# Hybrid decoder layer on one core: output projection and second MLP product with activations stationary and weights moving

**Profile.** The page is one execution under the profiler, slowest core; times in us unless marked ns, Lnnn a source line. Parts: engine busy times, 40 slices in busy tenths (PEclk is TensorE's granted clock), DMA queues, the critical chain, the costliest instruction groups (busy, mean ns, idle before and its releaser), DMA issues.

```text
span 1407.7 us, 21376 instructions
## 1 busy us (share of the span) xinstructions
PE 1375.2 (98%) x8613; PEld 1342.1 (95%) x8613; DVE 553.7 (39%) x1005; ACT 453.7 (32%) x874; POOL 161.7 (11%) x192
## 2 busy tenths in 40 slices
PE   6999999999999999999999999999999999999996
PEld 5989999999999999989999999999999999999985
DVE  5367642222222263884323323323223233232367
ACT  6355533111111253454133042140330421412423
POOL 3001582000000014430000000000000000000054
PEclk9999999999999999999999999999999999999997
DMA  9100001111111122220111111111111111111103
GB/s 306 41 31 31 16 31 36 45 46 46 45 46 46 45 91 75 75 83 1 45 46 46 45 45 45 45 45 45 45 45 45 45 45 45 45 45 40 51 0 127
DMA packets 28788, 74.56 MB, mean 53 GB/s; under 512 B 2722, under 2 KB 12088, under 8 KB 28703
## 3 DMA queue, kind: packets, MB, share of 16 engines
q1 hardware_dynamic: 19207, 65.84, 14.2%
q10 hardware_dynamic: 8400, 4.46, 1.2%
q0 software_dynamic: 1120, 3.39, 0.7%
HBM read 68.85 MB, written 5.92 MB: 53 GB/s over the span
## 4 chain that ended last, share of the span: by engine, by line
PE 91%; DVE 4%; DMA 2%; ACT 1%; issue 1%; POOL 0%; SPq 0%; ACTq 0%; POOLq 0%; DVEq 0%
PE ps L1232 29%; PE ps L1233 28%; PE ps L1234 28%; PE ps L1251 3%; DVE acc L1195 1%; PE ps L1383 1%; DMA xre<-in_x_prompt 1%; DVE hh L1200 1%; DMA raw<-in_weights 1%; DVE rsy L1084 1%; PE ps L1437 1%; DMA xre_s<-in_x_sample 0%; PE ps L1344 0%; DVE acc L1137 0%; DVE xn L1064 0%
## 5 line engine op out<-in xcount | busy, mean ns | idle before, releaser
L1232 PE MATMUL ps<-xn,wr 128*128 128x384 f32 (+1 forms) x1344 | 443.1, 330 | 2.1 <-issue 1.5
L1233 PE MATMUL ps<-xn,wr 128*128 128x384 f32 (+1 forms) x1344 | 440.4, 328 | 0.0
L1234 PE MATMUL ps<-xn,wr 128*128 128x384 f32 (+1 forms) x1344 | 440.0, 327 | 0.0
L1232 PEld LDWEIGHTS ps<-xn,wr 128*128 128x128 f32 x1344 | 253.3, 188 | 5.6 <-issue 3.3
L1233 PEld LDWEIGHTS ps<-xn,wr 128*128 128x128 f32 x1344 | 253.3, 188 | 0.0
L1234 PEld LDWEIGHTS ps<-xn,wr 128*128 128x128 f32 x1344 | 253.2, 188 | 0.0
L1232 PE MATMUL ps<-ff,wr 128*128 128x384 f32 (+2 forms) x720 | 237.6, 330 | 0.0
L1233 PE MATMUL ps<-ff,wr 128*128 128x384 f32 (+2 forms) x720 | 236.6, 329 | 0.0
L1234 PE MATMUL ps<-ff,wr 128*128 128x384 f32 (+2 forms) x720 | 236.2, 328 | 0.0
L1120 DVE TENSOR_TENSOR ff<-sqa,ff 128x384 fp32r<-128x384 f32 (+1 forms) x96 | 51.5, 537 | 267.3 <-ACT ff L792 267.0
L1137 DVE TENSOR_TENSOR acc<-acc,ps 128x384 f32<-128x384 f32 (+2 forms) x168 | 88.6, 530 | 167.5 <-PE ps L1234 166.7
(11 more groups left out here) (213 smaller groups left out, 1576.2 us busy)
## 6 DMA issues: line engine op xcount, KB each, us to landing
raw<-in_weights SPq DMA_DIRECT2D x106, 512.0 KB, 3.4
xrow<-in_x_prompt SPq DMA_DIRECT2D x8, 512.0 KB, 10.8
xre<-in_x_prompt ACTq DMA_DIRECT2D x8, 512.0 KB, 5.9
out_y_prompt<-yrow SPq DMA_DIRECT2D x8, 512.0 KB, 2.6
bias_rev<-bias_by_distance POOLq DMA_DIRECT2D x1, 1024.0 KB, 10.8
gbc<-in_norm_pre_mix SPq DMA_DIRECT2D x1, 512.0 KB, 5.8
vcache<-in_cache_v_win POOLq DMA_DIRECT2D x1, 512.0 KB, 9.1
kcache<-in_cache_k_win SPq DMA_DIRECT2D x1, 512.0 KB, 11.7
```

What stands on the lines that cost most here:

```text
L1232: pe.matmul(out, wh, rh, start=(i == 0), stop=False)
L1233: pe.matmul(out, wh, rl, start=False, stop=False)
L1234: mm = pe.matmul(out, wl, rh, start=False, stop=(i == last))
```

**Starting point.**

| | us |
|---|---|
| median of three runs (1408.2 to 1413.29) | 1408.28 |
| the profiled execution, its time | 1409.46 |
| its span, first to last instruction | 1407.7 |
| PE busy | 1375.2 |
| DVE busy | 553.7 |
| ACT busy | 453.7 |
| POOL busy | 161.7 |

**Task.**

```python
# 1024 prompt rows and 8 x 8 sample rows of width 1024; d_ff is 4096
def finish_layer(x, attn_o, pool_z, ga, gp, ...):
    a = attn_o @ w_attn_up
    p = pool_z @ w_pool_up
    m = jax.nn.sigmoid(ga) * a + jax.nn.sigmoid(gp) * p
    h = x + rms_norm(m @ w_out, g_post_mix)
    f = jnp.square(jax.nn.relu(rms_norm(h, g_pre_mlp) @ w_mlp_up)) @ w_mlp_down
    return h + rms_norm(f, g_post_mlp)
```

**Patch.** In the output projection and in product 2 of the MLP the operands trade places: 128 rows of activations are the stationary operand, and the weights move, 512 columns in a matmul. The result of a tile is 128 rows by 1024 columns in two banks of PSUM, rows on partitions. With that:

- `row_products` has six matmuls for each 128 features of a tile (three products of parts by two halves); the sample's 64 high and 64 low rows stand side by side in one stationary operand (`sample_products`, four matmuls), and a matmul by `fold` adds the halves at the end (`sample_sum`).
- A norm's sum runs along the free axis: ACT squares and sums in one instruction, the root and the reciprocal are one column wide. POOL's additions, the matmuls by ones and the transposes of `x` and of the output are gone. The first norm's result is turned by PE, nine tiles (`n_turn`), for product 1, which stays as it was.
- `x` is loaded as rows, and the sum `h` goes to memory (`residual_rows`) and comes back during the last block's second product (`hb`); all of these transfers are issued by POOL.
- The four weight units of a block's product 2 all stand in `dn`, filled while product 1 runs. In each block the tiles of product 2 run in the order 0 to 8, the sample rows last. In the last block DVE follows each tile with its norm, its residual sum, and SP with its store.

The diff, cut to its core:

```diff
-        xre = at("xre", [P, KD, ROWS], XN)
-        xw = at("xw", [P, 2, 2, D], XN, f32r)
+        xs = at("xs", [P, KD, 2, SROWS], R24 + KD * 2 * D * 4, f32r)
+        dn = at("dn", [P, FB, 2, D], R16, f32r)
+        ff = at("ff", [P, FB, 2 * ROWS], R24, f32r)
+        acc = at("acc", [P, NBLK, D], R32)
...
+            gain(g2, 42, 1)
+            gain(g3, 50, 2)
+            pool.wait_ge(m_lo, 2 * NC_)
+            gain(g1, 34, 0)
+            x_row(0)
+            x_row(1)
+            for r in range(RT):
+                pool.wait_ge(h_r, r + 1)
+                pool.dma_start(h_dram[r, lanes(r), :], h[lanes(r), r % 3, :]).then_inc(h_out[r % 3], 16)
+                if r + 2 < RT:
+                    x_row(r + 2)
...
+            for r in ORDER:
+                pool.dma_start(hb[lanes(r), r, :], h_dram[r, lanes(r), :]).then_inc(hb_in[r], 16)
...
+            def product_root(r):
+                act.wait_ge(done, G_E + r + 1)
+                act.activation(two(junk[q, :]), ps[q, pair(r), :], ACT.Square, accum_out=rstat[q, 0, r:r + 1]).then_inc(e_sq, 1)
+                act.wait_ge(e_sq, r + 1)
+                act.activation(rstat[q, 1, r:r + 1], rstat[q, 0, r:r + 1], ACT.Sqrt, bias=eps[q], scale=1.0 / D)\
+                    .then_inc(e_sd, 1)
...
+            def gained(r):
+                dve.wait_ge(e_sq, r + 1)
+                dve.tensor_tensor(two(h[q, r % 3, :]), ps[q, pair(r), :], two(g1[q, :]), ALU.mult)
+                dve.wait_ge(e_sd, r + 1)
+                dve.reciprocal(rstat[q, 1, r:r + 1], rstat[q, 1, r:r + 1]).then_inc(e_free, 1)
+                dve.wait_ge(xr_in[r % 2], 16 * (r // 2 + 1))
+                dve.scalar_tensor_tensor(out=h[q, r % 3, :], in0=h[q, r % 3, :], scalar=rstat[q, 1, r:r + 1],
+                                         in1=xr[q, r % 2, :], op0=ALU.mult, op1=ALU.add).then_inc(h_r, 1)
...
+            dve.wait_ge(g_bc[2], 16)
+            for p in range(DOWNS):
+                gather(LAST, p)
+                    scaled(p)
+                    finish(p)
...
+            def row_products(out, stationary, moving, first, last):
+                (sh, sl), (mh, ml) = stationary, moving
+                for s, m, start, stop in ((sh, mh, first, False), (sh, ml, False, False), (sl, mh, False, last)):
+                    mm = [pe.matmul(out[:, half, :], s, m[:, half * 512:(half + 1) * 512], start=start, stop=stop)
+                          for half in range(2)]
...
+            def out_tile(r, k0=0, k1=KD):
+                if r >= 3 and k0 == 0:
+                    pe.wait_ge(e_free, r - 2)
...
+            def n_turn(r):
+                pe.wait_ge(n_r, r + 1)
+                for k in range(KD):
+                    mm = turn(ps[:, 6 + k // 4, (k % 4) * P:(k % 4) * P + n], n2[0:n, r % 2, k * P:(k + 1) * P], n)
...
+            def down_tile(blk, p):
+                if p == 0:
+                    pe.wait_ge(f_lo, blk * UPS + up_at(blk, FB - 1, 0) + 1)
+                if r == NC_:
+                    pe.wait_ge(f_lo, blk * UPS + UPS)
+                for k in range(FB):
+                    if p == 0:
+                        pe.wait_ge(w_lo, blk * 8 + (U_M + FB + k + 1))
...
+            out_tile(3)
+            n_turn(0)
+            out_tile(4)
+            n_turn(1)
+            out_tile(5, 0, 4)
+            n_turn(2)
+            out_tile(5, 4)
+            n_turn(3)
...
+                for p in range(DOWNS):
+                    down_tile(blk, p)
+                    if is_block(blk, LAST) and p == RT - 1:
+                        sample_sum(ps[:, 0:2, :], acc_s, y_fold)
```

More of the change, by code:

```diff
@@ L342, in build @@
[L342 to L354, removed]
@@ new lines, in split_mlp @@
+                dst = wr[:, (x + 1) % 2, 0, :] if x % 8 < FB else dn[:, x % 8 - FB, 0, :]
+                act.activation(dst, raw[:, x % 2, :], ACT.Copy).then_inc(w_hi, 1)
+            for e in range(2, KD):
+                split(U_E + e)
+            split(U_M)
+            act.wait_ge(m_lo, 2 * NC_)
+            act.activation(xs[:, :, :, :], xn[:, :, :, SEQ:ROWS].rearrange("p a k n -> p k a n").bitcast(f32), ACT.Copy)\
+                .then_inc(xs_r, 1)
+            act.wait_ge(state_out, 16 * 2)
@@ new lines, in _ @@
+            n_high(5)
+            h_root(7)
+            act.wait_ge(es_p, 1)
+            act.activation(two(s_both[:, :]), ps[:, pair(RT - 1), :], ACT.Copy).then_inc(es_c, 1)
+            split(U_M + 1)
+            n_high(6)
+            split(U_M + 2)
+            hidden(0, 0, 0)
+            product_root(8)
+            n_high(7)
+            split(U_M + 3)
+            h_root(8)
+            hidden(0, 1, 0)
+            hidden(0, 2, 0)
+            hidden(0, 3, 0)
+            hidden(0, 0, 1)
@@ L1128, in gather @@
[L1128 to L1133 removed]
+            for e in range(2, KD):
+                lo(U_E + e)
+                if e in (2, 4):
+                    for last in range(2):
+                        mix_low(e // 2, last)
+            lo(U_M)
@@ L1158, in _ @@
-            for m, c in EARLY:
-                gather(0, m, c)
+            gained(0)
+            gained(1)
+            normed(0)
+            gained(2)
+            normed(1)
+            normed(2)
+            gained(3)
+            n_low(0)
+            normed(3)
+            gained(4)
+            n_low(1)
+            normed(4)
+            n_low(2)
+            gained(5)
+            n_low(3)
+            normed(5)
+            gained(6)
+            n_low(4)
+            normed(6)
+            gained(7)
@@ new lines, in sample_products, with m_rows, f_rows @@
+            def sample_products(out, both, moving, first, last):
+                for part in range(2):
+                    for half in range(2):
+                        mm = pe.matmul(out[:, half, :], both, moving[part][:, half * 512:(half + 1) * 512],
+                                       start=first and part == 0, stop=last and part == 1)
+                return mm
+            def m_rows(k, r):
+                return xn[:, 0, k, r * P:(r + 1) * P], xn[:, 1, k, r * P:(r + 1) * P]
+            def f_rows(k, r):
+                return ff[:, k, r * P:(r + 1) * P], ff[:, k, LO + r * P:LO + (r + 1) * P]
@@ new lines, in sample_sum @@
+            def sample_sum(out, src, inc):
+                for half in range(2):
+                    mm = pe.matmul(out[0:SROWS, half, :], fold[:, :], src[:, half * 512:(half + 1) * 512], start=True, stop=True)
+                mm.then_inc(inc, 1)
+            for k in range(KD):
+                need(U_E + k)
+                pe.wait_ge(m_lo, 2 if k == KD - 1 else 1)
+                for r in (2, 0, 1) if k == 0 else range(3):
+                    if k == 0 and r == 0:
+                        pe.wait_ge(freed["D"], D0)
+                    mm = row_products(ps[:, pair(r), :], m_rows(k, r), slot(U_E + k), k == 0, k == KD - 1)
+                    if k == KD - 1:
+                        mm.then_inc(done, 1)
```

807 lines of the change are left out of this document (330 added, 477 removed).

**Outcome.** The kernel now needs 2.3% less time.

The changed kernel takes 1378.72 us (median of 4 runs, 1377.89 to 1379.26), the kernel before in the same session 1410.78. The ratio is 0.9769, 95% interval 0.974 to 0.9799. The profiled execution took 1378.8 us, with a span of 1377.0.

The account below looks back on a forecast made before the run. PE, busy 1375.2 of 1407.7 us, was taken as the bound. Terms of -6.8, -0.5 and -22.4 us make -29.7 from 1409.46, 1379.8; the median lying 1.2 lower gives 1378.5 us, range 1366 to 1397 (chance 0.8).

Parts of the forecast that it names:

- projection and block 0: Output projection with the first block's product 2 and product 1: 201.2 us forecast against 208.05, a gain of 6.8 us.
- loop: Six loop blocks: product 1 unchanged, product 2 gains 0.1 us a block, nothing replaces a wait; 0.5 us less in all.
- end: Last block's second product to the program's end: 47.3 us of product plus 11 us, 58.3 against 80.71, 22.4 us less.
- the 1.2 us taken off: Whole kernel: the sum 1379.8 us follows the profiled execution; the median shown was 1.2 us lower, giving 1378.5.
- The matmuls: Product 2 and projection: wide matmuls at 227.5 ns; the exchange gains 0.1 us a block and 0.2 in the projection.
- the rival with 234 ns: Projection and product 2: each wide matmul takes 234 ns, 13.9 us more, 1392.4 us in all; chance 0.20.
- The fixed part: All wide matmuls, two rivals: it grows with columns (1386.4 us, chance 0.05) or vanishes on a shared stationary operand (1363.7, 0.07).
- Nine turns: Projection and block 0: eight transposes for each tile on PE, 1.0 us a turn, 9.0 us added.
- the fold: Sample tile's sum of halves in plain f32, counted as four wide passes, 0.9 us on PE.
- The turns' cover: Projection: a 7.2 us ACT and DVE chain behind each tile, hidden by the next tile's 10.9 us, 3.7 to spare.
- The rival of an uncovered chain: Projection or last tiles: waits of 1.5 to 2.2 us at nine turns, about 1395; chance 0.10, or 0.04 no longer faster.
- PE's 9.9 us for POOL's sums: End of the layer: PE's waits for POOL's sums, 9.9 us, listed among what goes.

**Why the prediction was right.**

The time forecast was 1378.5, measured 1378.72, and the terms hold one by one: projection and block 0 200.52 for 201.2, loop 567.48 for 568.3, end 58.2 for 58.3. That the total agrees to 0.2 us is luck: together the three stretches are 1.6 us below the sum, the program reaches the first of them 0.7 us later than before (503.38 for 502.71), and the 1.2 us taken off, because the median had lain that far below the profiled execution, has no counterpart now (1378.72 and 1378.8).

- **The matmuls.** Taking 227.5 ns for the wide ones was the choice on which most hung: 208 of them take 47.2 us in the loop for 47.32 predicted. The reason given, that the weights' place differs, was the right thing to look at, and what counts about the place is now known better: the distance of the two operands modulo 256 bytes. The new buffers happen to begin alike, which the prediction didn't look at; to that extent the choice was lucky. Had `dn` been laid 32 bytes on, the rival with 234 ns would have been the result (1388.68, where it said 1392.4; the projection's part of it stayed fast).
- **The fixed part** doesn't go with the columns, and doesn't vanish for a second matmul on the same stationary operand: 120.0 and 226.9 ns, and a load for each.
- **Projection and block 0.** The sum is right to 0.7 us because errors of its parts cancel. Nine turns take 7.0 us, not 9.0 (seven of 0.79, one of 0.85, one of 0.64); the fold takes 1.86, not 0.9; waits are 0.4, not 2.0. The projection's matmuls take 95.8 us without that wait, not 94.6 (those from `wr` 234 to 255 ns), block 0's product 1 47.9, not 47.4, its product 2 47.49, not 47.3.
- **The turns' cover.** The chain is 7 us and the tile between covers it; without the tile it costs PE 7 us and then 1.9 us of slow clock. The rival of an uncovered chain was a real mechanism, whose full price is 8.9 us a turn; its condition didn't occur, since GpSimd's transfers have room.
- **The end.** The 11 us behind PE came out at 11.0, from other parts: the prompt tile's rest is 0.8 us, as predicted, but the fold took 1.94 us for 1.1, and reciprocal, square and store were a little shorter in return. The rows of `h` came back in 6.6 us (10.8 for the sample's) where 3.4 was taken, and no wait of DVE names them.
- **What goes at the end.** The sum went by what remains, so it didn't need the old end's split. But the prediction listed PE's 9.9 us for POOL's sums first among what goes, and that attribution was too generous: with these sums one column wide the old kernel gains 1.9 us, and its interval reaches none. By the traces the rest of the 22.5 us lies in DVE's whole-chunk work between its gathers, and in reciprocals, turns and copies behind PE. The experiment splits off POOL's sums alone; how the rest divides isn't shown.

**What to carry to other kernels.**

When operands trade places and PE's time for the product hardly changes (here 47.2 us for 47.4, with fewer but wider matmuls), look for the gain in the work between and behind the matmuls: here 30 of 31 us lie in the two stretches where the norms stand, now finished tile by tile inside the next tile's matmuls, and one in the product loop. Sum the chain that stands between two dependent pieces of PE and put at least that much independent matmul work between; an uncovered chain costs its length and the clock behind it. A wait that names an engine says who came last, not who was slow: follow it back one or two steps before giving that engine the price.

**What wasn't expected of the hardware.**

The pace of a 512-column matmul changes by 3% with the distance of its operands' starts: 226.9 ns at 0 and 256 bytes, 232.4 at 128, 233.3 at 32 either way, 233.1 at 64, 234.2 at 96. It isn't every shape's: 384 columns with operands 96 bytes apart took 173.5 ns, no more on top than the fast wide ones, though at 64 bytes, in one run, up to 176.7. And the fold's two plain f32 matmuls are four instructions in the trace and take 1.86 us in the projection at a granted clock of 1.00, some 0.43 us from one start to the next: that is 1.9 times a wide matmul of the f32r kind, of the same 512 columns. The Trainium skill (FP8 and Floating Point Precision, "TensorE Precision Notes") has true f32 as four passes through the array; two matmuls of four passes of 512 columns at 2.4 GHz are an estimate of 1.71 us, and the trace's 1.86 us agrees within a tenth. The prediction had counted four passes in all.
